# Three weight pieces, the first pair's queries and keys between its tiles' retention, and attention steps of two groups in pairs 3 to 8

### What is the reference?

```python
u = rms_norm(x, pre_norm_gain)                          # x: 16 x 4096 x 1024, float32
fq, fk, fv, fz, ff, rq, rk, rv, rz = split(u @ w_in)    # w_in: 1024 x 4104
# attention with a forget gate: 8 heads of 64, causal
c   = cumsum(log_sigmoid(ff + bias))
fox = softmax(fq @ fk.T / 8 + c[t] - c[s], causal) @ fv * silu(fz)
# retention: 4 heads of 128, rotary on rq and rk, chunkwise state, group norm
ret = group_norm(retention(rotary(rq), rotary(rk), rv)) * silu(rz)
y   = x + rms_norm(concat(fox, ret) @ w_out, post_norm_gain)
```

### What was edited?

The weights are loaded and scaled in three pieces (retention and forget columns; fq and fk; fv and fz) where there were two. In the first iteration nothing is put behind any more: fq and fk of the first pair are projected where ORDER has them, between the retention of tile a and that of tile b. In pairs 3 to 8 of each sequence (p = 2 to 7) an attention step takes up to two groups of the same heads: values, values, scores, scores. ORDER is rearranged for all iterations. Ten matmuls whose result nobody uses are put ahead of the transposes of the last two tiles.

```diff
...
 COLD_R = 2
 COLD_M = 2
-VS_AHEAD = 2
+DOUBLE = (2, 3, 4, 5, 6, 7)
 COL = {"fq": 0, "fk": 512, "fv": 1024, "fz": 1536, "ff": 2048, "rq": 2056, "rk": 2568, "rv": 3080, "rz": 3592}
-W_PIECE = {"rq": 0, "rk": 0, "rv": 0, "rz": 0, "fq": 1, "fk": 1, "fv": 1, "fz": 1}
-W_COLS = [(2048, 4104), (0, 2048)]
+W_PIECE = {"rq": 0, "rk": 0, "rv": 0, "rz": 0, "fq": 1, "fk": 1, "fv": 2, "fz": 2}
+W_COLS = [(2048, 4104), (0, 1024), (1024, 2048)]
 def bcast_ap(ap, dims):
...
+        self.step = []
+        self.step_of_pair = []
+        for p in range(self.n_pairs):
+            self.step_of_pair.append(len(self.step))
+            width = 2 if p % self.NP in DOUBLE else 1
+            for hp in range(4):
+                lo = self.number(p, hp, 0)
+                hi = lo + p % self.NP + 1
+                while lo < hi:
+                    k1 = min(lo + width, hi)
+                    self.step.append((lo, k1))
+                    lo = k1
+        self.step_of_pair.append(len(self.step))
+        self.step += [(self.n, self.n + 1), (self.n + 1, self.n + 2)]
+        self.values = []
+        lo = 0
+        for k0, k1 in self.step:
+            self.values.append((lo, max(lo, k1 - 2)))
+            lo = max(lo, k1 - 2)
     def number(self, p, hp, jj):
         return self.first[p] + hp * (p % self.NP + 1) + jj
...
 ORDER = """
 wscale B 0 / ff B / gn cb / load_cs b / f_add B / rq a 0 / load c / rq a 1 / rot_q a / load_cs a / square c / radd_q a /
-rot_k a / fz ca 0 / fz ca 1 / tanh_f ca / gate_f ca / rstd c / rk a 0 / rk a 1 / mt e / lf B / fz cb 0 / fz cb 1 / radd_k a /
-gate_f cb / rv a 0 / tanh_f cb / rt a / rv a 1 / rz a 0 / rz a 1 / rvs a / tanh_r a / xn c / xt c / gate_r a / csum B /
+fz ca 0 / fz ca 1 / tanh_f ca / gate_f ca / mt e / rstd c / rk a 0 / rot_k a / rk a 1 / lf B / radd_k a / fz cb 0 / fz cb 1 /
+xn c / rv a 0 / tanh_f cb / gate_f cb / rz a 0 / rz a 1 / rv a 1 / rvs a / tanh_r a / rt a / xt c / gate_r a / csum B /
 out0 e 0 / out0 e 1 / osq0 e / og0 e / cumsum B / out1 e 0 / out1 e 1 / Sd a / osq1 e / mt f / load d / sc a / orstd e /
-og1 e / wscale B 1 / fqk0 B 0 / fqk0 B 1 / fqk0_out B / ro a / kv a / stb a / post e / oret a / rq b 0 / st a / rq b 1 /
-out0 f 0 / out0 f 1 / rot_q b / radd_q b / store e / bn a / reload f / rk b 0 / rk b 1 / gr a / osq0 f / out1 f 0 / radd_k b /
-out1 f 1 / og0 f / rv b 0 / rot_k b / rv b 1 / rt b / osq1 f / gn a / og1 f / rvs b / post f / orstd f / rz b 0 / rz b 1 /
-tanh_r b / gate_r b / fqk1 B 0 / rstd d / square d / kv b / reload e+ / fqk1 B 1 / store f / fqk1_out B / sc b / Sd b / st b /
-fqk2 B 0 / fqk2 B 1 / fqk2_out B / xn d / ro b / oret b / stb b / fqk3 B 0 / fqk3 B 1 / bn b / gr b / fv a 0 / xt d / fv a 1 /
-fv_out a / fv b 0 / fv b 1 / fv_out b / fqk3_out B / wohalf B
+og1 e / wscale B 1 / fqk0 B 0 / fqk0 B 1 / fqk0_out B / st a / kv a / stb a / ro a / post e / oret a / rq b 0 / rq b 1 /
+out0 f 0 / out0 f 1 / rot_q b / radd_q b / store e / bn a / reload f / osq0 f / rk b 0 / rk b 1 / out1 f 0 / gr a / radd_k b /
+out1 f 1 / og0 f / rot_k b / osq1 f / gn a / og1 f / rvs b / post f / orstd f / rv b 0 / rv b 1 / rz b 0 / rz b 1 / tanh_r b /
+rt b / gate_r b / fqk1 B 0 / rstd d / square d / kv b / reload e+ / fqk1 B 1 / fqk1_out B / sc b / Sd b / st b / fqk2 B 0 /
+store f / fqk2 B 1 / xn d / ro b / oret b / stb b / fqk2_out B / fqk3 B 0 / fqk3 B 1 / bn b / wscale B 2 / fv a 0 / xt d /
+gr b / fv a 1 / fv_out a / fv b 0 / fv b 1 / fv_out b / fqk3_out B / wohalf B
 """
...
         s = clock["step"]
         clock["step"] += 1
         last = gr.first[p + 1] if p is not None else gr.n
-        if p is not None and s == gr.first[p]:
+        k0, k1 = gr.step[s]
+        if p is not None and k0 == gr.first[p]:
             plan.append(("aw", p, 0))
             plan.append(("w", p, 0))
-        while clock["vs"] < last and clock["vs"] <= s + VS_AHEAD:
+        while clock["vs"] < last and clock["vs"] < gr.values[s][0] + N_VS:
             plan.append(("vs", clock["vs"], 0))
             clock["vs"] += 1
         plan.append(("att", s, 0))
-        if s >= 2 and gr.is_last(s - 2):
-            pp, hp, jj = gr.of[s - 2]
-            plan.append(("nrm", 4 * pp + hp, 0))
+        for k in range(*gr.values[s]):
+            if gr.is_last(k):
+                pp, hp, jj = gr.of[k]
+                plan.append(("nrm", 4 * pp + hp, 0))
     stages = iteration_stages()
     for it in range(TP + 4):
...
                 here.append((stage, tile[who], part))
-        n = gr.first[C + 1] - gr.first[C] if C is not None else (2 if it == TP + 2 else 0)
-        if it == 1:
-            second = ("fqk0", "fqk1", "fqk2", "fqk3", "fqk0_out", "fqk1_out", "fqk2_out", "fqk3_out", "fv", "fv_out", "wohalf")
-            late = [x for x in here if x[0] in second or (x[0] == "wscale" and x[2] == 1)]
-            here = [x for x in here if x not in late] + late
+        n = gr.step_of_pair[C + 1] - gr.step_of_pair[C] if C is not None else (2 if it == TP + 2 else 0)
         total = sum(COST.get(x[0], 0.0) for x in here)
-        early = min(n, 2)
+        early = min(n, 1 if C is not None and gr.step[gr.step_of_pair[C]][1] > gr.first[C] + 1 else 2)
         rest = n - early
         spent, given = 0.0, 0
         if it == TP + 2:
...
-        w_in = [[sem(f"w_in{k}_{kc}") for kc in range(8)] for k in range(2)]
+        w_in = [[sem(f"w_in{k}_{kc}") for kc in range(8)] for k in range(3)]
...
-        w_ready = [sem(f"w_ready{k}") for k in range(2)]
+        w_ready = [sem(f"w_ready{k}") for k in range(3)]
...
                     e.wait_ge(radd_done, 2 * g + 2)
                     cold_transposes(stage, g, qk)
                 elif stage == "mt" and g >= NG - COLD_M:
+                    if g == NG - COLD_M:
+                        for _ in range(10):
+                            e.matmul(pS[0][:, 1, :], lhsT=ident[:, :], rhs=bcast_ap(maskneg[:, 0:1], [[128, 128], [0, 4], [1, 128]]), start=True, stop=True)
                     e.wait_ge(mulf_done, 4 * (g // 2 + 1))
                     e.wait_ge(gn_done, g + 1)
                     cold_transposes(stage, g, mixed[:, g % 4, :])
...
                         m = e.matmul(pj[b][:, h * 128:(h + 1) * 128], lhsT=rqkT[:, h, :], rhs=st_b[:, h, :], start=False, stop=True)
                     m.then_inc(pj_full[b], 1)
                 elif stage == "att":
-                    if g >= 2:
-                        values(g - 2)
-                    if g < gr.n:
-                        scores(g)
+                    for k in range(*gr.values[g]):
+                        values(k)
+                    for k in range(*gr.step[g]):
+                        if k < gr.n:
+                            scores(k)
                 elif stage in ("out0", "out1"):
                     half = int(stage[3])
                     b, n = ring[stage, g]
...
                         e.wait_ge(vs_full, gr.number(p - 1, 3, 0) + 1)
                     e.activation(out=VA[:, g % NT, :, 0:64], in_=bank[:, :].rearrange("p (h d) -> p h d", h=FOX_HEADS),
                                  func=AF.Copy).then_inc(pj_taken[b], 1)
-                elif stage == "att" and g < gr.n:
-                    e.wait_ge(s_full, g + 1)
-                    n = 384 if gr.is_last(g) else 512
-                    e.activation(out=PT[:, g % N_PT, :, 0:n], in_=pS[g % 2][:, :, 0:n], func=AF.Exp, scale=0.125).then_inc(pt_full, 1)
+                elif stage == "att":
+                    for k in range(*gr.step[g]):
+                        if k < gr.n:
+                            e.wait_ge(s_full, k + 1)
+                            n = 384 if gr.is_last(k) else 512
+                            e.activation(out=PT[:, k % N_PT, :, 0:n], in_=pS[k % 2][:, :, 0:n], func=AF.Exp, scale=0.125).then_inc(pt_full, 1)
                 elif stage in ("osq0", "osq1"):
                     half = int(stage[3])
                     if half == 0 and g > 0:
...
             e.memset(VA[:, :, :, 64:65].rearrange("p a b c -> p (a b) c"), 1.0).then_inc(pool_init, 1)
             reset_state()
             load_weights(1)
+            load_weights(2)
             e.wait_ge(const_in, 16 * 7)
             e.wait_ge(pool_init, 1)
             for stage, g, part in plan:
```

### Where does the old version spend its time?

The page is one execution under the profiler, slowest core; times in us unless marked ns, Lnnn a source line. Parts: engine busy times, 40 slices in busy tenths (PEclk is TensorE's granted clock), DMA queues, the critical chain, the costliest instruction groups (busy, mean ns, idle before and its releaser), DMA issues.

```text
span 2120.3 us, 62149 instructions; the slowest of 8 cores (2112.6 to 2120.3 us)
## 1 busy us (share of the span) xinstructions
PE 1994.3 (94%) x21184; PEld 1171.8 (55%) x21184; DVE 977.3 (46%) x2210; ACT 1435.6 (68%) x1888; POOL 1325.5 (63%) x2142
## 2 busy tenths in 40 slices
PE   1699999999999999999999999999999999999976
PEld 0355555555655565555555555556566565655643
DVE  1466655555443444334246665555444433433412
ACT  0034556667778888888884455667777888888884
POOL 3245556666666677676674566666766667766653
PEclk9799999999999999999999999999999999999988
DMA  8524443333322232322224533333333232322102
GB/s 157 104 68 98 101 94 100 84 89 88 89 76 69 59 84 71 69 51 70 49 69 103 125 96 94 93 94 74 78 84 88 60 84 56 83 51 45 52 11 71
DMA packets 238124, 168.54 MB, mean 79 GB/s; under 512 B 199552, under 2 KB 207872, under 8 KB 237824
## 3 DMA queue, kind: packets, MB, share of 16 engines
q1 hardware_dynamic: 232320, 154.06, 30.0%
q0 software_dynamic: 5504, 10.50, 3.0%
HBM read 93.24 MB, written 33.55 MB: 60 GB/s over the span
## 4 chain that ended last, share of the span: by engine, by line
PE 88%; issue 3%; DVE 2%; DMA 2%; POOL 2%; ACT 2%; SPq 0%; DVEq 0%; POOLq 0%; ACTq 0%
PE pj L445 31%; PE pS L463 15%; PE pO L487 13%; PE pj L532 11%; PE pj L583 11%; PE pS L468 2%; ACT PT L636 1%; DMA dT_s<-dT 1%; PE pj L563 1%; POOL VS L895 1%; PE pj L555 1%; PE pj L548 1%; DMA cst<-cossin 1%; PE pj L520 1%; PE pj L564 1%
## 5 line engine op out<-in xcount | busy, mean ns | idle before, releaser
L636 ACT ACTIVATE PT<-pS 128x1024 bf16<-128x1024 f32 (+1 forms) x1088 | 1068.6, 998 | 414.9 <-PE pS L463 322.7
L895 POOL TENSOR_TENSOR VS<-VA,w 128x260 bf16<-128x260 bf16 x1088 | 688.9, 653 | 229.4 <-ACT w L608 117.2
L445 PE MATMUL pj<-W,uT 128*128 128x512 bf16 x3072 | 766.6, 383 | 3.1 <-DVE gfox L762 1.6
L487 PEld LDWEIGHTS pO<-VS,PT 128*128 128x128 bf16 x8448 | 395.7, 98 | 226.6 <-issue 93.0
L487 PE MATMUL pO<-VS,PT 128*128 128x65 bf16 x8448 | 446.1, 194 | 30.1 <-ACT PT L636 12.5
L445 PEld LDWEIGHTS pj<-W,uT 128*128 128x128 bf16 x3072 | 262.3, 98 | 338.4 <-issue 108.5
L463 PE MATMUL pS<-QT,KT 64*128 64x256 bf16 (+1 forms) x4352 | 422.1, 272 | 0.0
L532 PE MATMUL pj<-uT,W 128*128 128x256 bf16 x2048 | 263.4, 275 | 14.5 <-DVE QT L784 6.5
L583 PE MATMUL pj<-WO,mixT 128*128 128x512 bf16 x1008 | 256.2, 384 | 0.6 <-DVE gfox L762 0.3
L532 PEld LDWEIGHTS pj<-uT,W 128*128 128x128 bf16 x2048 | 188.2, 98 | 64.4 <-issue 41.7
L664 DVE TENSOR_TENSOR t_cos<-pj,cst 128x512 f32<-128x512 f32 x128 | 87.9, 687 | 205.7 <-PE pj L445 197.8
(11 more groups left out here) (82 smaller groups left out, 1728.3 us busy)
## 6 DMA issues: line engine op xcount, KB each, us to landing
xin<-x SPq DMA_DIRECT2D x64, 512.0 KB, 4.0
xres<-x SPq DMA_DIRECT2D x64, 512.0 KB, 4.4
y<-o_sb SPq DMA_DIRECT2D x64, 512.0 KB, 4.4
W<-w_in POOLq DMA_DIRECT2D x8, 514.0 KB, 23.9
W<-w_in POOLq DMA_DIRECT2D x8, 512.0 KB, 53.5
cst<-cossin SPq DMA_DIRECT2D x64, 64.0 KB, 3.5
WO<-w_out POOLq DMA_DIRECT2D x8, 256.0 KB, 35.9
rqkT<-qk SPq DMA_TRANSPOSE x62, 3.1
```

What stands on the lines that cost most here:

```text
L445: m = e.matmul(pj[b][:, :], lhsT=uT[(g // 2) % 2][:, kc, (g % 2) * 128:(g % 2 + 1) * 128], rhs=W[:, kc, COL[stage]:COL[stage] + 512], star ...
L487: m = e.matmul(pO[:, o:o + 65], lhsT=PT[:, k % N_PT, hh, c0:c0 + 128], rhs=VS[:, k % N_VS, x, hh, :], start=(jj == 0 and x == 0 and r == 0 ...
L636: e.activation(out=PT[:, g % N_PT, :, 0:n], in_=pS[g % 2][:, :, 0:n], func=AF.Exp, scale=0.125).then_inc(pt_full, 1)
L895: e.tensor_tensor(out=VS[:, g % N_VS, :, :, :], in0=VA[:, 2 * jj:2 * jj + 2, 2 * hp:2 * hp + 2, :], in1=bcast_ap(w[:, 2 * jj, 2 * hp:2 * h ...
```

### How fast was the old version?

| what | number |
|---|---|
| time, median of 3 runs | 2118.21 us (2115.88 to 2121.37) |
| the profiled execution: its time, and the span of its slowest core | 2121.91 us, 2120.3 us |
| spans of the 8 cores | 2112.6 to 2120.3 us |
| TensorE, matmuls | 1994.3 us busy, 94% of the span |
| ScalarE | 1435.6 us, 68% |
| GpSimd | 1325.5 us, 63% |
| VectorE | 977.3 us, 46% |
| TensorE's share of the chain that ended last | 88% |
| exponential of one group, ScalarE (L636), x1088 | 998 ns mean, 1068.6 us in all |
| matmuls of values (L487), x8448, and of scores (L463), x4352 | 446.1 us and 422.1 us |

### What happened to the run time?

Change in run time: -1.1%.

The kernel after takes 0.9886 of the time of before, 95% interval 0.9864 to 0.9908: by that ratio 2095.6 us against 2119.8 us, 24.2 us less. (The median of its four runs, 2106.3 us, is not used: in two of them the cores of one die ran at a lower granted clock; the other two took 2095.93 and 2094.16 us.) The profiled execution took 2095.93 us. The spans of its eight cores lie between 2086.5 and 2094.3 us, on average 2091.2 us where before it was 2115.7 us.

A forecast was written before the change was run, and what follows sets the result against it. TensorE was taken to bound the kernel almost throughout. From 2118 us, 12 us net for the paired steps and 7 us for the head came off: 2099 us, range 2084 to 2116 us.

The forecast's parts named there:

- What bounds it: Whole kernel: TensorE bounds it almost throughout (88% of the chain); only less work or less waiting there saves time.
- The saving per merge: Pairs 3 to 8: each merged step saves 0.11 to 0.18 us, 120 of them 13 to 21 us.
- The new waits: Pairs 7 and 8: two exponentials of 998 ns back to back between steps add 2 to 8 us of waits.
- The order: Outside the paired steps and the head: the new order has little to win; no size given.
- The head: Between 60 and 100 us: fq and fk of the first pair, put into TensorE's gaps, end 7 us earlier.
- The tail: End of the kernel: the added matmuls cost about what a higher clock there returns.
- The other side: Paired steps: exponentials late at most of 144, 0.2 us each, plus 10 us bank waits: 2127 us; slower 0.09.

### Why was the prediction right?

The main cause of the measured 24.2 us is that in pairs 3 to 8 of each sequence two groups of values, and then two groups of scores, stand beside each other on TensorE. With single steps and all else of the change the kernel took 2115.9 us, 0.9982 of before; with the two groups of a step alternating (values, scores, values, scores) it took 2117.8 us, 0.9991 of before; the change itself takes 2095.6 us, 0.9886 of before.

- **What bounds it.** The prediction began with TensorE bounding the kernel, so that only less work on it, or fewer waits of it, could count. That held: on the slowest cores its busy time fell by 22.8 us and the span by 26.0 us, and its share of the chain that ended last is 86% (88% before).
- **The saving per merge.** The prediction read from the timeline that a block of values has a fixed cost of 0.07 us and that leaving the scores costs 0.11 us, and that a pair of groups pays each once: 0.11 to 0.18 us. The mechanism held, the size was low: 0.20 us a merge. The scores were read rightly (twice 0.325 us less 0.543 us is 0.11 us). The block of values was mis-sized: it was read from two rows rounded to 0.01 us (0.28 and 0.35 us), while the medians before, 0.284 us for six matmuls and 0.347 us for eight, leave 0.09 us for the block, and 16 in one block took 0.601 us, 0.09 us less than twice eight. The low end of the forecast, 0.11 us, counted the scores alone. The seven pairs from 3 to 9 of one sequence hold 60 merges, and TensorE's busy time in them fell from 380.0 to 368.2 us on one core, 0.196 us a merge. For the 120 merges of both sequences that makes some 23.5 us, where 13 to 21 us were forecast. The Trainium skill, TensorEngine Tiling (Array Packing), under Key Properties, says that a change of tiling mode drains TensorE; scores use 64 rows of the array a head and values all 128. The kernel that alternates agrees with it as far as time goes, since with as many changes between the two forms as before nothing was saved; the drain itself no run here shows, and the page gives no time for it.
- **The new waits.** 2 to 8 us were set against it, since two exponentials stand back to back. TensorE's idle time in pairs 3 to 9 rose on one core from 3.2 to 5.6 us in the first sequence and from 4.0 to 5.7 us in the second, 4.1 us for both: within the range. But only 1.1 us of the 5.6 us were for exponentials; most of the rest was for VectorE's and GpSimd's results. Net 18.9 us, against 12 forecast.
- **The order.** "Little to win elsewhere" is half right. In pairs 10 to 16 nothing moved (523.5 and 523.4 us), and with single steps the new order gave nothing in pairs 3 to 9. But it halves the added waits of the paired steps (4.9 us in one sequence of one core with the old order, 2.4 us with the new): in the old order they alone brought the kernel to 2107.2 us and saved 13.1 us in those pairs, with the new one 18.9 us. The prediction did not see that one part of the change was worth more beside the other.
- **The head.** The prediction put the first pair's projections fq and fk, which had stood behind all other work, into TensorE's gaps and took 7 us off. The gaps were read rightly: between 60 and 100 us TensorE stood still for 14.7 us before and 7.7 us after (means of the six cores of each whose records are complete). What was missed is that nothing was set against it: between 100 and 120 us TensorE now stood still for 6.7 us instead of 1.1 us. The prediction looked at the 4.6 us wait for scaled weights, and not at what the smaller pieces do to the transfers. With pieces of 1024 columns the core read only 108 to 127 GB/s between 40 and 60 us (168 to 178 before), the output weights came late, and VectorE, waiting for them, held TensorE for 3.7 to 8.0 us on the eight cores. So the start of pair 3 came only 2.6 us earlier on the mean of the cores, and even that is hardly clear of the spread: it lay at 186.6, 188.1 and 188.4 us in the three kernels with this head, and at 189.2 and 187.7 us in the two with the old one. With the piece of 2048 columns loaded whole the wait for the output weights was gone and the rate was 167 to 175 GB/s, but TensorE waited 8.6 to 18.0 us for the weights of fq and fk, and the kernel took 2096.4 us, no less.
- **The tail.** The ten added matmuls were said to cost about what a higher clock there returns. The stretch from pair 16 to the end gave 1.9 us on the mean of the cores. On the slowest core the prediction's reading holds:

```profile
2070.23 4.14 PE L529 MATMUL pS<-mask_s,ident_s 128*128 128x512 bf16 x10
2074.21 1.06 PE L515 MATMUL pS<-ident_s,mixed 128*128 128x128 bf16 x16
2075.84 3.61 PE L607 MATMUL pj<-WO,mixT 128*128 128x512 bf16 x16 [0.57 <-DVE mixT L714]
```

```profile
2098.85 1.86 PE L496 MATMUL pS<-ident_s,mixed 128*128 128x128 bf16 x16 [2.11 <-POOL mixed L906]
2100.87 5.20 PE L583 MATMUL pj<-WO,mixT 128*128 128x512 bf16 x16 [0.16 <-DVE mixT L688]
```

  The first rows are of after, the others of before. The added matmuls ran at a granted clock of 0.55, took 4.14 us and let the transposes begin 3.8 us after the last values, not 2.1 us; the transposes and the 16 output matmuls behind them ran at 1.00 (0.64 before) and were faster. From the last values to the last output matmul it took 12.5 us, against 12.6 to 13.1 us on the cores before. But on five other cores the added matmuls ran at 1.00 themselves, took 2.32 us, and the transposes began 2.1 us after the last values as they had before, so the ten cost nothing there and the stretch took 10.8 us. In the kernel with single steps the same two kinds of core stand side by side: 12.5 to 13.1 us where the ten ran at 0.50 to 0.55, 10.8 us where they ran at 1.00. So the term was put at nothing without the case in which they run fast. A kernel that leaves out these matmuls and nothing else was not tried.
- **The other side.** The case for a loss, late exponentials at most steps and 10 us of waits for banks, did not come: the waits for exponentials in pairs 3 to 9 of one sequence were 1.1 us in all. Its own terms also do not make 2127 us: 144 times 0.2 us and 10 us, against gains of 17 us (the middle of 13 to 21) and 7 us, give some 2133 us.

So 19 us were forecast to be saved and 24.2 us were, with three errors that partly cancel: by the two profiles (24.5 us apart) the pairs gave 6.9 us more, the head 4.4 us less, and the tail and the second sequence's first pairs 3 us more. That the sum came within 4 us of the measured time is in part luck.

### What carries over to other kernels?

On an engine that is busy almost throughout, look for a fixed cost between blocks of different form: read two blocks of different length from start to start, split each into a part per instruction and a rest, and put blocks of one form beside each other where the buffers allow it. Then look at the order of the stages again: here the same pairing was worth 13 us in its own stretch in one order and 19 us in another. A transfer made smaller so that it ends sooner may delay all that stand behind it, as the output weights here: follow the last one in the queue, not only the first. When work is moved into gaps, ask also what the engines that free its banks will then be waiting for.

### What was not expected of the hardware?

Loading the same columns of the weights in 16 transfers of 1024 columns in place of eight of 2048 lowered the rate of the core's transfers between 40 and 60 us from 174 to 108 GB/s on one core, with nothing else changed but what the scaling waits for, while the transfer engines were no less busy (1.04 against 0.97 of their time). In the three kernels with pieces of 1024 columns the rate there was 100 to 127 GB/s on every core, in the three with pieces of 2048 it was 166 to 178 GB/s. The number of packets hardly differs: 5632 on that queue against 5504 on this core, and 3072 of them of 2048 bytes in either kernel. But such a packet took 300 ns on average with the smaller pieces and 194 ns with the larger. Why is open.
